# A two-pass FP32 transformer block: who subtracts the low weight parts, and the order of loads where the feed-forward net turns to its last product

**Profile.** How to read it: one execution, slowest core, us unless ns; L and a number is a source line. 1 busy time by engine, 2 the same in 40 slices (tenths; PEclk the granted TensorE clock), 3 DMA queues, 4 the chain that set the end, 5 groups by cost and what they waited for, 6 DMA issues and landing times.

```text
span 1426.0 us, 18049 instructions
## 1 busy us (share of the span) xinstructions
PE 1389.0 (97%) x6801; PEld 1158.1 (81%) x6801; DVE 941.7 (66%) x1658; ACT 483.8 (34%) x850; POOL 203.0 (14%) x228
## 2 busy tenths in 40 slices
PE   7999999999998999999999999999999998999997
PEld 6989889889887877778777888888888886888887
DVE  5838458367476853544567966677777777776665
ACT  6323213213334442121235533343444443222222
POOL 4001201201213000000005000000000013444441
PEclk9999999999999999999999999999999999999999
DMA  5111201211313220010133133144444449789602
GB/s 179 44 46 31 60 30 31 60 30 45 102 46 116 69 82 30 30 60 27 33 107 115 45 113 107 62 162 163 144 140 152 160 169 338 267 300 313 231 30 118
DMA packets 108821, 156.42 MB, mean 110 GB/s; under 512 B 6400, under 2 KB 67904, under 8 KB 108352
## 3 DMA queue, kind: packets, MB, share of 16 engines
q1 hardware_dynamic: 108736, 155.28, 32.3%
HBM read 112.79 MB, written 42.47 MB: 109 GB/s over the span
## 4 chain that ended last, share of the span: by engine, by line
PE 90%; DVE 4%; issue 2%; DMA 1%; SPq 1%; POOL 1%; ACT 1%; POOLq 0%; DVEq 0%; ACTq 0%
PE PS L1815 13%; PE PS L1817 13%; PE PS L1816 13%; PE PS L2130 8%; PE PS L2132 8%; PE PS L2131 8%; PE PS L2160 5%; PE PS L2162 4%; PE PS L2161 4%; PE PS L2018 2%; PE PS L2043 2%; PE PS L1957 1%; PE PS L1878 1%; PE PS L1959 1%; PE PS L1961 1%
## 5 line engine op out<-in xcount | busy, mean ns | idle before, releaser
L1815 PE MATMUL PS<-XH,WH 128*128 128x512 f32 (+1 forms) x448 | 175.7, 392 | 4.7 <-issue 4.7
L1817 PE MATMUL PS<-XH,WL 128*128 128x512 f32 (+1 forms) x448 | 168.1, 375 | 0.0
L1816 PE MATMUL PS<-XL,WH 128*128 128x512 f32 (+1 forms) x448 | 167.7, 374 | 0.0
L1460 DVE TENSOR_TENSOR xT<-PS,xT 128x512 f32<-128x512 f32 x128 | 87.8, 689 | 52.1 <-PE PS L1817 50.8
L1666 DVE TENSOR_TENSOR xT<-PS,xT 128x512 f32<-128x512 f32 x120 | 81.1, 689 | 50.8 <-PE PS L2162 48.6
L1815 PE MATMUL PS<-YH,WH 128*128 128x512 f32 x256 | 104.2, 407 | 0.7 <-issue 0.7
L1815 PEld LDWEIGHTS PS<-XH,WH 128*128 128x128 f32 x448 | 84.3, 188 | 21.3 <-issue 6.5
L1817 PE MATMUL PS<-YH,WL 128*128 128x512 f32 x256 | 100.5, 393 | 0.0
L1816 PE MATMUL PS<-YL,WH 128*128 128x512 f32 x256 | 99.8, 390 | 0.0
L1817 PEld LDWEIGHTS PS<-XH,WL 128*128 128x128 f32 x448 | 84.2, 188 | 15.7
L1816 PEld LDWEIGHTS PS<-XL,WH 128*128 128x128 f32 x448 | 84.4, 188 | 15.2 <-issue 0.7
(11 more groups left out here) (379 smaller groups left out, 3442.2 us busy)
## 6 DMA issues: line engine op xcount, KB each, us to landing
forms_hi<-HS SPq DMA_DIRECT2D x56, 256.0 KB, 2.4
raw<-in_f_w_up_dram SPq DMA_DIRECT2D x11, 1024.0 KB, 5.9
rawE<-in_f_w_gate_dram SPq DMA_DIRECT2D x10, 1024.0 KB, 5.7
raw<-in_f_w_down_dram SPq DMA_DIRECT2D x40, 256.0 KB, 3.5
raw<-in_a_w_in_dram SPq DMA_DIRECT2D x8, 1024.0 KB, 5.3
forms_lo<-U SPq DMA_DIRECT2D x32, 256.0 KB, 2.4
XH<-forms_hi SPq DMA_DIRECT2D x16, 512.0 KB, 6.2
XL<-forms_lo SPq DMA_DIRECT2D x12, 512.0 KB, 6.9
```

The lines of the kernel that those rows point to most:

```text
L1460: v.tensor_tensor(xt, PS[:, g % NB, :], xt, ALU.add).then_inc(s_fd, 1)
L1815: mm(dst, wh, xh, start=(k == 0), stop=False)
L1816: mm(dst, wh, xl, start=False, stop=False)
L1817: last = mm(dst, wl, xh, start=False, stop=(k == len(tiles) - 1))
```

**Timings so far.**

- median of 3 runs: 1427.88 us (1427.53 to 1431.14)
- the profiled execution, its own time: 1427.88 us
- its span in the profile: 1426.0 us
- mean granted TensorE clock: 0.995
- TensorE busy: 1389.0 us, 97%
- VectorE busy: 941.7 us, 66%
- ScalarE busy: 483.8 us, 34%
- GpSimd busy: 203.0 us, 14%
- DMA: 156.42 MB, mean 110 GB/s

**Computes.**

```python
memn = rmsnorm(mem, norm_mem)                    # mem: 256 x 1024
h = x                                            # x: 1024 x 1024
hn = rmsnorm(h, norm_mix[0])
h = h + mlstm_mix(hn, a_w_in[0], a_conv_w[0], a_gate_b[0], a_norm[0], a_w_out[0])   # 4 heads, dk 128, dv 256
h = h + cross_attn(rmsnorm(h, norm_x[0]), memn, x_w_q[0], x_w_kv[0], x_w_o[0])      # 4 heads of 256
h = h + swiglu(rmsnorm(h, norm_ffn[0]), f_w_gate[0], f_w_up[0], f_w_down[0])        # width 2816
return rmsnorm(h, norm_final)

def swiglu(xn, w_gate, w_up, w_down):
    return (jax.nn.silu(xn @ w_gate) * (xn @ w_up)) @ w_down
```

**Modification.** Six things are moved.

- The low parts of the strips: VectorE did both halves of every strip from the second on. Now GpSimd does both halves, but in the eight strips of `LO_SHARED`, where GpSimd does the first and VectorE the second, counted by `s_wlod`.
- The low part of the first up strip (`split_up`, VectorE, between the sums of squares) becomes `split_lo` on GpSimd, and ScalarE does `split_hi` of that strip within its squares and not ahead of them.
- The low part of the last gated rows (`y10`) goes from VectorE to GpSimd.
- Form 5 is loaded where form 0 was, once `form_lo(0)` is done, and behind the stores of the loop's last turn. Form 6 is loaded first of all, into the upper half of `raw`.
- Because of that `load_down(1)`, which writes this half, is issued after `form_lo(6)`. `xT[:, 0:2]` of the residual is loaded at once behind the forms; before, `xT[:, 1]` waited for form 5.
- `form_hi` of 2 to 5 comes after the last three `split_form_hi` on ScalarE, and `form_lo` of 2 to 5 after the last loop turn on VectorE.

```diff
@@ -66,6 +66,7 @@
     NB = 4
 
     RAW2 = {AT["mk", 1]: 0, AT["mk", 3]: 0, AT["mv", 0]: 1, AT["mv", 2]: 1, AT["q", 0]: 1}
+    LO_SHARED = [AT["mk", 1], AT["mk", 2], AT["mk", 3], AT["wo", H - 1], AT["mv", 1], AT["mv", 2], AT["mv", 3], AT["q", 0]]
     DMAS, dmas = [], [0, 0]
     for n, (kind, _) in enumerate(STRIPS):
         dmas[n in RAW2] += 2 if kind == "qk" else 1
@@ -306,7 +307,7 @@
         raw2 = [raw[:, g * 1024:(g + 1) * 1024].rearrange("p (t u n) -> p t u n", t=2, u=2) for g in range(2)]
         raw_last = QK4[1].rearrange("p k s -> p (k s)")
         xform = [xT[:, k, :].rearrange("p (u s) -> p u s", u=2) for k in range(KT)]
-        first_forms = xform[2:7] + [xform[1], xform[2]]
+        first_forms = xform[2:7] + [xform[2], raw[:, 1024:].rearrange("p (u s) -> p u s", u=2)]
         U11, U12, U21, U22 = U[:, 0, 0:HALF], U[:, 1, 0:HALF], U[:, 0, HALF:], U[:, 1, HALF:]
         UQ = [U11, U12, U21, U22]
         GQ = [SG[:, 0, 0:HALF], SG[:, 1, 0:HALF], SG[:, 0, HALF:], SG[:, 1, HALF:]]
@@ -505,6 +506,8 @@
         def strip_lo_ready(eng, n):
 
             eng.wait_ge(s_wlo, n + 1)
+            if n in LO_SHARED:
+                eng.wait_ge(s_wlod, LO_SHARED.index(n) + 1)
 
         def raw_of(n):
             return raw_v[RAW2[n]] if n in RAW2 else raw[:, :]
@@ -589,7 +592,7 @@
             def load_strassen(s):
 
                 if s == 1:
-                    sp.wait_ge(s_wlu, 2)
+                    sp.wait_ge(s_wlo, NF + 2)
                 if s >= 2:
                     blocks_lo_ready(sp, s - 2)
                 load_cols(strip_raw[s % 2][:, :], (f_w_gate, f_w_up)[s % 2], 1 + s // 2).then_inc(s_ld[s % 2], 16)
@@ -648,26 +651,26 @@
                     load_strassen(s + 2)
                 if s == NS - 1:
                     load_down(0)
-                    load_down(1)
+                    load_first(6)
                     sp.wait_ge(s_pp, PROD * (NS - 1))
-                    for f in range(6):
+                    for f in range(5):
                         load_first(f)
-                    sp.dma_start(xT[:, 0, :], xd[:, 0, :]).then_inc(s_xr[0], 16)
+                    sp.dma_start(xT[:, 0:2, :], xd[:, 0:2, :]).then_inc(s_xr[0], 16)
                 j, late = s // 2, s % 2
                 if j and j <= PLAIN and not late:
                     for f in (0, 1, 5, 2, 6, 3, 4):
                         store_plain(j, f)
-                if s == NS - 1:
-                    sp.wait_ge(s_fl, 1)
-                    load_first(6)
                 if j > PLAIN:
                     for f in FORM_ORDER[4 * late:4 + 4 * late]:
                         store_form(j, f)
+            sp.wait_ge(s_fl, 1)
+            load_first(5)
+            sp.wait_ge(s_fl, 5)
+            sp.dma_start(xT[:, 4:6, :], xd[:, 4:6, :]).then_inc(s_xr[2], 16)
             sp.wait_ge(s_fl, 6)
-            sp.dma_start(xT[:, 1, :], xd[:, 1, :]).then_inc(s_xr[0], 16)
+            sp.dma_start(xT[:, 2:4, :], xd[:, 2:4, :]).then_inc(s_xr[1], 16)
             sp.wait_ge(s_fl, 7)
-            sp.dma_start(xT[:, 2:4, :], xd[:, 2:4, :]).then_inc(s_xr[1], 16)
-            sp.dma_start(xT[:, 4:6, :], xd[:, 4:6, :]).then_inc(s_xr[2], 16)
+            load_down(1)
             for f in (2, 3):
                 sp.wait_ge(s_yst[f], 16 * (NJ - 2))
             sp.dma_start(xT[:, 6:8, :], xd[:, 6:8, :]).then_inc(s_xr[3], 16)
@@ -732,13 +735,17 @@
             def split_lo_half(n, u):
 
                 pool.wait_ge(s_whi, n + 1)
-                for q in range(2):
-                    at = slice((2 * u + q) * HALF, (2 * u + q + 1) * HALF)
-                    last = gp.tensor_tensor(WL[:, n % 2, at], raw_of(n)[:, at], WH[:, n % 2, at].bitcast(F32), ALU.subtract)
-                if u:
+                at = slice(u * KT * P, (u + 1) * KT * P)
+                last = gp.tensor_tensor(WL[:, n % 2, at], raw_of(n)[:, at], WH[:, n % 2, at].bitcast(F32), ALU.subtract)
+                if u or n in LO_SHARED:
                     last.then_inc(s_wlo, 1)
-                else:
+                elif n == 0:
                     last.then_inc(s_wl0, 1)
+
+            def split_lo(n):
+                pool.wait_ge(s_whi, n + 1)
+                gp.tensor_tensor(WL[:, n % 2, :], raw[:, :], WH[:, n % 2, :].bitcast(F32),
+                                 ALU.subtract).then_inc(s_wlo, 1)
 
             def scan(h, p):
                 if p >= 3:
@@ -798,8 +805,12 @@
                 kind, h = STRIPS[n]
                 for r in range(NGROUPS[kind]):
                     run_parts(n, r, todo)
+                    if r < 2:
+                        split_lo_half(n + 1, r)
                     if NGROUPS[kind] == 1:
                         run_parts(n, "mid", todo)
+                        if n + 1 not in LO_SHARED:
+                            split_lo_half(n + 1, 1)
                 run_parts(n, "end", todo)
 
             def block_lo(s, m):
@@ -816,6 +827,7 @@
                 gp.tensor_tensor(dst(1), src, hi, ALU.subtract).then_inc(s_w2l, 1)
 
             sumsq(2, 1)
+            split_lo(NF + 1)
             pieces(5, range(KT))
             for s in range(1, NS):
                 for m in W_POOL:
@@ -829,11 +841,16 @@
                     down_lo(g + 1, 2)
                 if g + 2 < NC * NP2:
                     down_lo(g + 2, 0)
-                if g in (17, 18):
-                    u = g - 17
-                    pool.wait_ge(s_lh, u + 1)
-                    at = slice(u * 1024, (u + 1) * 1024)
-                    gp.tensor_tensor(LWL[:, at], raw_last[:, at], LWH[:, at].bitcast(F32), ALU.subtract).then_inc(s_ll, 1)
+                if g == 17:
+                    for u in range(2):
+                        pool.wait_ge(s_lh, u + 1)
+                        at = slice(u * 1024, (u + 1) * 1024)
+                        gp.tensor_tensor(LWL[:, at], raw_last[:, at], LWH[:, at].bitcast(F32), ALU.subtract).then_inc(s_ll, 1)
+                if g == 18:
+                    for u in range(2):
+                        pool.wait_ge(s_y10h, u + 1)
+                        at = slice(u * HALF, (u + 1) * HALF)
+                        gp.tensor_tensor(y10(1, u), U[:, :, at], y10(0, u).bitcast(F32), ALU.subtract).then_inc(s_y10l, 1)
             for t in range(TT):
                 rms(t, MT + t + 1)
 
@@ -1055,7 +1072,7 @@
                         if r == 3:
                             for q in range(4):
                                 evac(n, q)
-                    elif (kind, h) == ("wo", H - 1) or (kind, h) == ("xo", H - 1) and r < KT + 3:
+                    elif (kind, h) == ("wo", H - 1) or (kind, h) == ("xo", H - 1) and r < KT:
                         square(n, r)
                     elif kind == "mv":
                         held.append((n, r))
@@ -1150,9 +1167,10 @@
                     act.wait_ge(s_hst[n % 3], 16 * ((n - 1) // 3))
                 sc.activation(HS[n % 3][:, :], yforms(j)[f], ACT.Copy).then_inc(s_yhi, 1)
 
-            split_hi(NF + 1)
-            for r in range(KT + 3, 2 * KT):
+            for r in range(KT, 2 * KT):
                 square(NF - 1, r)
+                if r == KT + 2:
+                    split_hi(NF + 1)
             silu_first(0)
             silu_first(1)
             pieces(5, range(KT))
@@ -1182,15 +1200,15 @@
                     form_hi(0)
                     form_hi(1)
                 copy_out(s, 1)
-                if s + 1 == NS:
-                    for f in range(2, 6):
-                        form_hi(f)
                 if j > PLAIN:
                     for f in FORM_ORDER[4 * late:4 + 4 * late]:
                         split_form_hi(j, f)
                 if not late:
                     silu(s, 0)
                     silu(s, 1)
+                if s + 1 == NS:
+                    for f in range(2, 6):
+                        form_hi(f)
                 copy_out(s, 2)
             form_hi(6)
             down_hi(1, 0)
@@ -1527,14 +1545,11 @@
                     run_parts(n, r, todo)
                     if kind == "mk":
                         run_parts(n, "mid", todo)
-                    if NGROUPS[kind] == 1 or r in (1, 2):
-                        for u in range(2) if NGROUPS[kind] == 1 else (r - 1,):
-                            dve.wait_ge(s_whi, n + 2)
-                            at = slice(u * KT * P, (u + 1) * KT * P)
-                            last = v.tensor_tensor(WL[:, (n + 1) % 2, at], raw_of(n + 1)[:, at],
-                                                   WH[:, (n + 1) % 2, at].bitcast(F32), ALU.subtract)
-                        if NGROUPS[kind] == 1 or r == 2:
-                            last.then_inc(s_wlo, 1)
+                    if n + 1 in LO_SHARED and r == 0:
+
+                        dve.wait_ge(s_whi, n + 2)
+                        v.tensor_tensor(WL[:, (n + 1) % 2, KT * P:], raw_of(n + 1)[:, KT * P:],
+                                        WH[:, (n + 1) % 2, KT * P:].bitcast(F32), ALU.subtract).then_inc(s_wlod, 1)
```

(33 more changed lines are left out.)

**Predicted.** TensorE, busy 97% of the span, was taken as the bound, so time moves only where it idles. 1427.9 us minus 6 in the strips plus 6 at the turn gave about 1428; predicted 1428.5 us, range 1421 to 1436.

**Effect.** The edit cost 1.6% of the run time.

| | before | after |
|---|---|---|
| median | 1427.97 us (1427.53 to 1431.14) | 1451.53 us (1450.19 to 1452.69) |
| profiled execution, its own time | 1427.88 us | 1449.25 us |
| its span | 1426.0 us | 1447.5 us |
| TensorE busy / not busy in the span | 1389.0 / 37.0 us | 1392.6 / 54.9 us |
| mean granted clock | 0.995 | 0.990 |

The changed kernel is slower: ratio 1.0162, interval 1.0148 to 1.0175, or 23.6 us by the medians. Of the 21.5 us between the two spans, 17.9 us are idle time of TensorE (54.9 - 37.0) and 3.6 us are matmuls that took longer (1392.6 - 1389.0). The profiled execution of the changed kernel is the quickest of its kind; the six that were timed showed a granted clock of 0.986 to 0.990, so the trace holds 21.5 of the 23.6 us.

A forecast was written before the change was run, and what follows sets the result against it.

The forecast's parts named there:

- 6 us won in the weight strips: Weight strips: TensorE idles 8.3 us in three stretches, of which 6 us were counted as won by moving low parts to GpSimd.
- 6 us lost at the turn to the down products: Turn to the down products: first addition starts near 1200.5 us instead of 1194.2, behind two transfers in a row; adds 6 us.
- TensorE is busy 97% of the span, so the time moves only where it idles: Whole kernel: only TensorE's idle places count, and the change acts on two kinds, the strips and the turn.
- the sum: Whole kernel: 1427.9 us, minus 6 in the strips, plus 6 at the turn, or about 1428 us.
- GpSimd has the room: Shared strips and others: GpSimd can take half subtractions at 2.4 us each, VectorE's cost being 1.2, save in the scan.
- 8.3 us of TensorE's idle time: Strips: idle 3.6 us at 445 to 460 us, 2.9 at 500 to 520 and 1.9 at 755 to 770, together 8.3.
- The 1.9 us ahead of the last sum of squares: At 755 to 770 us: TensorE's idle 1.9 us, counted among the strips' 8.3 us, of which 6 were to be won.
- The path at the turn: Turn: form 5 leaves about 1184.5 us, lands near 1189.5; down weights land near 1199.5, addition starts near 1200.5; adds 6 us.
- The strongest way to the other side: Scan and turn: GpSimd's longer steps leave nothing won in strips, down weights land behind the residual at 1202; about 1436 us.

**Why the prediction was wrong.**

It forecast 1428.5 us, no change, with 6 us won in the weight strips and 6 us lost at the turn to the down products. Measured were 1451.53 us, ratio 1.0162 (1.0148 to 1.0175).

The main cause: work was moved from VectorE to GpSimd on the count that VectorE gives up 1.2 us a half strip and GpSimd has room for 2.4. But in these traces the two engines are not independent. A whole instruction of GpSimd holds up some of VectorE's that read SBUF, and it fell on steps that TensorE was waiting for. Two scalings of the attention's probabilities took 4.71 us instead of 0.62 beside two subtractions of GpSimd, and TensorE waited 5.6 us instead of 1.5. With GpSimd's work there cut into instructions a quarter as long, and more busy time in sum, the two took 1.48 us, the wait was 2.4 us and the kernel 1447.2 us. With only the low parts of the weight strips moved, the kernel before took 1441.2 us instead of 1429.0, ratio 1.0073. Of the whole loss of 1.62% the strips alone make 0.73, the first up strip 0.36 and the turn 0.34. The up strip and the turn have causes of their own, the place of a split in GpSimd's queue and two transfers in a row. In the matched traces the 21.5 us are 3.5 in the mk and mv strips, 5.4 at the end of the attention, 6.8 from there to behind the start of the up strip, 5.0 at the turn, and 1.3 near the end, less 0.5 that came back behind the turn.

The Trainium skill, page "SBUF — State Buffer", section "Who interferes with whom", states this: a VectorE instruction with two SBUF inputs contends with a GpSimd instruction that reads SBUF, one in a two-port mode contends too, and whoever issues first keeps the shared pair for the whole instruction. By that rule the trace agrees: the scaling, 352 ns in the median, lasts up to 2424 ns, beside an instruction of GpSimd of 2387 ns; an addition of two SBUF tensors is held likewise (4.88 us beside one of 5.02, with the up strip's split put ahead of the sum of squares); a `SCALAR_TENSOR_TENSOR` with one input in PSUM, between them, keeps its 0.74 us beside the running subtraction. That the scaling ran in a two-port mode is inferred: a scaling of 128x256 from SBUF to SBUF takes 351 ns in the kernel before, and one from PSUM 484 ns.

Point by point:

- "TensorE is busy 97% of the span, so the time moves only where it idles" was the right frame for a gain. For a loss it isn't: work taken from a busy engine and given to an idle one can make idle time where there was none. The wait of 5.6 us at the last turning of the probabilities and that of 6.1 us ahead of the up strip arose at places the sum didn't have.
- "GpSimd has the room" was the step that failed in the strips. The forecast took 6 us as won there, of 8.3 us of TensorE's idle time. None was: the strips alone cost 10.4 us by the ratio. The 1.9 us ahead of the last sum of squares did go, but with the up strip's part. In the mk and mv strips the changed kernel loses 3.5 us by 503.8 us: GpSimd's half, 2.4 us by itself, takes 3.4 us beside VectorE's, TensorE waits 4.3 us for it in two places, and VectorE's next subtractions with both inputs in SBUF take 2.2 us instead of 0.69. The kernel before showed a sign of this: beside VectorE's pair of low parts, GpSimd's power of one column took 1.40 us at 440.6 us, and 0.54 us at 447.2 us with VectorE idle, and VectorE's low part of half the up strip took 2.31 us beside a subtraction of GpSimd and 1.22 us with GpSimd idle. With all eight shared strips given back to VectorE the changed kernel took 1448.5 us, 0.3% less by the ratios, and at 503.8 us its matmuls were 0.3 us late and not 3.5.
- The up strip was left out of the sum. GpSimd's split of it stands in the program behind its part of the last sum of squares, which waits for TensorE's own; so it started at 777.4 us, after TensorE had run out of work, and took 4.5 us. TensorE waited 6.1 us, and 2.2 us more went to a low clock behind it (13.5 us late at the first matmul of the strip, 15.7 at 788 us). Those 2.2 us can't be put down to the longer wait: with the turn alone changed, 3.2 us were lost at the same place, and in the kernel before none. This part alone in the kernel before gave 1435.0 us, ratio 1.0036. That the squares come sooner, 1.9 us of wait gone, is a small return.
- The split put ahead of the sum of squares gave 1448.6 us, some 3 us less than the changed kernel: the wait of 6.1 us was gone, but five additions of squares took 8.74 us instead of 4.56, and TensorE waited 4.3 us for them. The wrong place in the queue and the hold by GpSimd are both in this term.
- The path at the turn was read rightly: form 5 leaves once the last stores are issued, is split, and only then the down weights of the next product are fetched. Against the matmuls ahead of the turn form 5 left 0.1 us before the time forecast and the addition started 1.3 us before it. In part errors cancelled: the two transfers took 4.01 and 3.30 us where some 5 each were set, and from the landing of the down weights to the addition it was 2.4 us where 1 was set. TensorE waited 9.5 us instead of 4.5. In the traces 5.0 us were lost here up to the restart of TensorE, and this part alone in the kernel before gave a ratio of 1.0034 (1.0018 to 1.0050), where 6 us had been set.
- The strongest way to the other side, 1436 us, had GpSimd's longer steps holding up the scan so that nothing was won in the strips, and the down weights landing behind the residual. The scan did slow down on VectorE (its scaling of `hs` took 746 ns in the mean instead of 351), but TensorE's wait for the scan grew only from 3.7 to 4.5 us. Most of the loss came from elsewhere.

The three parts alone add up to 1.43% and the whole is 1.62%. The rest, some 3 us, lies within the intervals, and 1.3 us of it has a place. To let GpSimd take the last gated rows, its two subtractions of the last weights were put in a row; VectorE's combination of down weights at 1390.1 us took 2.23 us beside them and not 0.42, and TensorE waited. This loss of 1.2 to 1.3 us stands in the trace of the changed kernel and of each of its three variants, and in none of the three traces of the kernel before with one part of the change. The move was not run by itself.

**What to carry to other kernels.**

Before work is moved from VectorE to GpSimd, list what VectorE does at that moment: here subtractions and additions with two operands in SBUF, and a one-source scaling from SBUF to SBUF, waited for the whole of GpSimd's instruction. A held operation does not show as idle time but as a long duration, so compare the longest of a line with its median. If the work has to move, cut GpSimd's instruction short, and keep it away from steps that TensorE waits for. For each piece of work that moves to another queue, look up what stands ahead of it there and when that is released: here an idle engine could not start, since the step ahead of it waited for TensorE itself.

**What the runs showed of the hardware that had not been expected.**

- The hold goes by the instruction. Beside GpSimd instructions of 2.4 us a scaling of 0.35 us lasted up to 2424 ns, beside ones of a quarter of the columns at most 809 ns, though GpSimd's work was a fifth longer in sum (5.64 against 4.68 us).
- It runs both ways. GpSimd's half of 2.4 us took 3.4 us when VectorE's subtraction of 1.2 us began at the same time.
- The clock behind a wait can differ between two executions of the same code. After the wait of 6.1 us the next matmuls ran at a lower granted clock, 0.83 in the mean of 770 to 790 us, where full speed is 2.4 GHz and the lower level 1.2 GHz. But with the turn alone changed it was also 0.83, at 765 to 785 us, behind the same wait of 1.9 us that the kernel before has there with a clock of 1.00. So a single trace doesn't price the clock: that execution lost 3.2 us there, and the one of the kernel before nothing. The busy time of TensorE grew by 3.6 us in all in the changed kernel, with the same matmuls.
